# Value product of a hybrid decoder step: three matmuls a chunk from a common buffer of mixed and own tokens, instead of four

## The chip, the cores and the metric

One Trainium2 chip, all 8 cores, each running the same program on its own share of the tokens. The metric is device time in microseconds of the slowest core.

## The reference, cut to what matters

One inference step of two layers: differential attention, SwiGLU, a pooling mixer, SwiGLU. The change lies in the attention of layer 0. With u the normalised rows, per head h:

```python
q, k, v = split(u @ w_qkv)                  # v: 8 heads of 256 columns; D_MODEL = 2048
p = softmax(scores)                         # two sub-heads, causal ALiBi
a = p[:, :, 0] - lam * p[:, :, 1]
out = a @ v                                 # for cached keys: a @ v_past, added
o = rmsnorm(out, subln_g) * (1 - lam_init)
h += o.reshape(b, t, D_MODEL) @ w_o
# new_v (the v rows themselves) is an output as well
```

The kernel doesn't compute v for all tokens. It forms `a @ u` per head (the *mixed* tokens, 2048 wide) and multiplies that by the value weights, which gives `a @ v`; the *own* tokens of the core times the same weights give the v rows that are put out.

## The kernel before, in words

Each core holds R0 = 56 token rows: 8 of one sample, 47 of the prompt (32 of its own and 15 before them) and one more row. All f32 operands are split into a high part (rounded to fp32r) and a low part (the rest), and products are made of those parts. A stationary operand of TensorE therefore holds 2 x 56 = 112 columns, [high | low], and is multiplied with the high and with the low part of the weights; the two halves of the result are added later by a *fold*.

**Units.** Weights and cache pages come as units of 128 x 2048 f32 (1 MiB) into slots of SBUF. SP issues the weights (L767) and POOL the pages by indirect DMA (L803), each strictly in order, and each waits (`wait_slot`) until the slot's former unit has been used. A unit has two halves of 1024 columns: ACT writes the high part (`split_hi`, L869) into one of four buffers `highs`, DVE the low part in place (`split_lo`, L1063), and PE's matmul on that half counts up `half_used`. The split of a half is ordered ("ahead") behind the step four halves earlier, and waits until PE has finished that one.

**Order.** The list ATTENTION, written out by generators, is walked by PE, ACT and DVE alike; each does its part of every entry, in that order. `_plan_stream` gives each unit its slot from that list. Nine slots serve this stretch: seven plain ones and two that are regions with another use first or last (PROB_SLOT, TURN_SLOT, and at the end OWN_SLOT, the two MIXED_SLOTS and VALUE_SLOT).

**The stretch of the change** (`walk_values`): MIXING gives the pages whose cached values are multiplied ahead of and between the four `x_half` entries, in which PE forms the mixed tokens of four chunks each (L1664, L1668) and ACT and DVE write their high and low parts to `mixed` (L990, L1272). Then come 16 value units v: head v // 2, eight of the 16 chunks each. `v_half (v, k)` is four chunks; a chunk has four matmuls of 256 columns (L1689): own tokens `xq` and mixed tokens `mixed`, each with high and low weights, into two PSUM banks. Halves of the pages 6 to 15 (`page_half`, L1593) stand between the value halves of units 0 to 9. After every second unit ACT takes the own rows from PSUM (L997) and DVE the mixed ones (L1281); one unit later PE folds them (`v_fold`, L1697) and ACT writes `v_own` and `oT` (L1004). Behind page 15 ACT and DVE copy the page result (`past_rows`, L1011 and L1307) and PE turns it in four steps (`past_out`, L1605) among the halves of units 10 and 11. At the end stand the norms over heads, group 0 (heads 0 to 5) among units 12 to 14: `head_square` and `head_sum` (L1324, L1614), ACT's root (L883, with a table load), `head_rate` on DVE (L1086 to L1334), `head_split` (L1018, L1340), then the output projection "wo" (L1454).

A unit whose slot is another's waits for that one: the wo units 8 and 9 of the stream take the slots of value unit 15 and of wo unit 0.

Of the kernel before, what the change touches and what calls it, by code (L numbers as in the profile page):

```python
# [24 lines left out]
P = 128  # L25
# [58 lines left out]
TAIL_KEY = 10  # L84
MIXING = ((0, 1), (2,), (3, 4), (5,))
MIXING_PAGES = sum(len(pages) for pages in MIXING)
# [116 lines left out]
def walk_values():  # L203
# [14 lines left out]
    for n, pages in enumerate(MIXING):  # L218
        for page in pages:
            for k in range(2):  # L220
                yield "page_half", (page, k)
                yield "ahead", 0
        yield "x_half", (n // 2, n % 2)
        yield "ahead", 0
    past = [(NPAGE - MIXING_PAGES + i // 2, i % 2) for i in range(4)]
    for v in range(DC):
# [78 lines left out]
def _plan_stream():  # L305
# [52 lines left out]
def _plan_banks():  # L358
    count, signals = [0] * 8, [0] * 8

    def turn(use, bank):
        TURN[use] = (bank, count[bank])
        count[bank] += 1
        signals[bank] += use[0] not in ("own", "mixed")
        SIGNAL[use] = signals[bank]
# [13 lines left out]
    for order_n, order in enumerate((ATTENTION, walk_out())):  # L379
        for what, n in order:  # L380
# [5 lines left out]
            elif what == "score":  # L386
                turn((what, n), 4 + n % 2)
            elif what == "new_score":
                turn((what, n), 4)
            elif what == "probs_turn":  # L390
                turn((what, n), n % 2)
            elif what == "p_score":
                turn((what, n), 6)
            elif what == "x_half":
                for c in range(8 * n[0] + KG * n[1], 8 * n[0] + KG * n[1] + KG):
                    turn(("px", c), PX_BANKS[c % 4])
            elif what == "p_turn":
                turn((what, n), 7)
            elif (what, n) == ("past_out", 0):
                turn((what, n), 5)  # L400
            elif what == "head_sum":
                turn((what, n), 4 + n)
            elif what == "v_half" and n[0] % 2 == n[1] == 0:
                turn(("own", n[0] // 2), n[0] // 2 % 2)
                turn(("mixed", n[0] // 2), 6 + n[0] // 2 % 2)
            elif what == "v_fold":
                turn((what, n), n % 2)
    turn(("mean", "gu0"), 6)
# [101 lines left out]
def build_program():  # L510
# [154 lines left out]
    def sem(name):  # L665
# [27 lines left out]
              "y_stored"))  # L693
    v_step = sem("v_step")
    k_own_set, state_set, last_set = map(sem, ("k_own_set", "state_set", "last_set"))
# [23 lines left out]
    with es, nc.Block() as block:  # L719
# [7 lines left out]
        def wait_free(engine, use):  # L727

            b, k = TURN[use]
            engine.wait_ge(free[b], k + 1)  # L730

        def wait_slot(engine, item):

# [3 lines left out]
            if kind == "home":  # L737
                if at == TURN_SLOT:
                    wait_full(engine, ("px", DC - 1))
                elif at == PROB_SLOT:  # L740
                    wait_full(engine, ("past_out", 0))
                elif at in MIXED_SLOTS + [OWN_SLOT]:
                    engine.wait_ge(half_used, halves_n(("w", U_WO - 1), 1))
# [112 lines left out]
        def _(act):  # L856
# [68 lines left out]
            def attention(what, n):  # L925
# [66 lines left out]
                elif what == "v_out":  # L992
                    act.wait_ge(half_used, halves_n(("w", U_V + 2 * n + 1), 1))
                    if n >= 4:
                        wait_full(act, ("v_fold", n - 4))
                    bank, _ = TURN["own", n]
                    act.activation(rows[n % 4][0:2 * R0, 0:VD], ps[bank][0:2 * R0, 0:VD], ACT.Copy)\  # L997
                        .then_inc(free[bank], 1)
                elif what == "v_folded":
                    src, done = wait_full(act, ("v_fold", n))  # L1000
                    if n == 0:
                        act.wait_ge(k_stored, 16)
                    for to, at in ((v_own, 0), (oT, 2 * R0)):
                        inst = act.activation(to[:, 2 * n:2 * n + 2, :], src[:, at:at + 2 * R0]  # L1004
                                              .rearrange("p (e t) -> p e t", e=2), ACT.Copy)
                    inst.then_inc(done, 1)
                elif what == "past_rows":

# [43 lines left out]
        def _(dve):  # L1052
# [138 lines left out]
            def attention(what, n):  # L1191
# [76 lines left out]
                elif what == "x_half":  # L1268
                    for c in range(8 * n[0] + KG * n[1], 8 * n[0] + KG * n[1] + KG):
# [5 lines left out]
                            op1=ALU.subtract).then_inc(done, 1)  # L1275
                elif what == "v_out":
                    dve.wait_ge(half_used, halves_n(("w", U_V + 2 * n + 1), 1))
                    if n >= 4:
                        wait_full(dve, ("v_fold", n - 4))
                    bank, _ = TURN["mixed", n]  # L1280
# [132 lines left out]
        def _(pe):  # L1413
# [121 lines left out]
            def attention(what, n):  # L1535
# [134 lines left out]
                elif what == "v_half":  # L1670
                    v, k = n
                    h, u = v // 2, U_V + v
                    own, both = TURN["own", h][0], TURN["mixed", h][0]
                    if v % 2 == k == 0:
                        take(("own", h))
                        take(("mixed", h))
# [4 lines left out]
                    if h == 0:  # L1681
                        for c in range(first, first + KG):
                            wait_free(pe, ("px", c))
                    for c in range(first, first + KG):
                        at = VD * (c - first)
                        parts = highs[(half - 1) % SPLIT][:, at:at + VD], lows(slot, HALF * k + at, HALF * k + at + VD)
                        for bank, tokens in ((own, xq[:, c, :]), (both, mixed[:, c, h, :])):
                            for part, w in enumerate(parts):
                                mm = pe.matmul(ps[bank][0:2 * R0, 0:VD], tokens, w, start=(c == 0 and part == 0),  # L1689
                                               stop=(c == DC - 1 and part == 1))  # L1690
                    mm.then_inc(half_used, 1)
                elif what == "v_fold":
                    out, done = take((what, n))
                    wait_free(pe, ("own", n))
                    wait_free(pe, ("mixed", n))
# [99 lines left out]
```

## Time and profile before

| | us |
|---|---|
| three runs, median | 1286.2 (1280.82 to 1316.35) |
| the profiled execution | 1289.39 |
| its span on the slowest core (core 1) | 1287.8 |
| its spans on all cores | 1270.8 to 1287.8 |
| mean granted TensorE clock by core | 0.949 to 0.958 |

Times in the profile are us from the first instruction of core 1; the time of an execution is 1.6 us longer than its span. PE is TensorE's matmuls, DVE VectorE, ACT ScalarE, POOL GpSimd, SP the queue that issues most transfers. The granted clock is a share of 2.4 GHz; it has two levels here, 1.0 and 0.5, so a number between is a mean over a stretch. Durations of single matmuls overlap; their cost is the step from one start to the next.

### The profile page before, as it was taken

The numbers are of one execution on the slowest core, as the hardware profiler recorded it, in microseconds if no ns is written. First come the engines' busy times: TensorE is split into PE (matmuls) and PEld (weight loads), VectorE is DVE, ScalarE is ACT, GpSimd is POOL, SyncE is SP. The second block draws the span as 40 slices with busy tenths as digits, with TensorE's granted clock in tenths as the row PEclk, the third lists the DMA queues.
The fourth block names the chain that finished last, engine by engine and source line by source line (L and its number), as shares of the span: only waits on it lengthen the run. The fifth ranks groups of instructions, "written<-read, shape, count | busy, mean of one in ns | idle before, by whom it ended". The sixth has DMA issues, their size and how long they took to land.

```text
span 1287.8 us, 18481 instructions; the slowest of 8 cores (1270.8 to 1287.8 us)
## 1 busy us (share of the span) xinstructions
PE 1059.6 (82%) x5686; PEld 731.3 (57%) x5686; DVE 966.0 (75%) x1048; ACT 823.9 (64%) x992; POOL 122.9 (10%) x108
## 2 busy tenths in 40 slices
PE   6699999799987899877777777757998777777776
PEld 5499989789985656445444544435544444343333
DVE  6965566388748899777777778777998777777776
ACT  5555444376746688767766766646887666776664
POOL 0601111112100200000100000012000000000000
PEclk9699999899989999999999899978999999999998
DMA  9867687459978999999999999999999999999992
GB/s 284 292 227 237 220 273 245 150 200 309 340 244 272 338 342 336 336 339 340 336 337 338 339 336 340 335 338 311 336 339 335 337 334 337 336 335 337 336 334 90
DMA packets 54253, 390.16 MB, mean 303 GB/s; under 512 B 6208, under 2 KB 6224, under 8 KB 7216
## 3 DMA queue, kind: packets, MB, share of 16 engines
q1 hardware_dynamic: 49072, 354.09, 81.8%
q0 software_dynamic: 4944, 34.85, 8.2%
q8 instruction: 50, 0.82, 0.2%
q14 instruction: 43, 0.35, 0.1%
q10 hardware_dynamic: 144, 0.05, 0.0%
HBM read 387.47 MB, written 1.49 MB: 302 GB/s over the span
## 4 chain that ended last, share of the span: by engine, by line
PE 38%; DMA 34%; DVE 9%; SPq 7%; ACT 6%; issue 5%; POOL 0%; ACTq 0%; DVEq 0%; POOLq 0%
DMA raw<-wgu 18%; PE ps L1454 14%; DMA raw<-wdn 13%; PE ps L1516 8%; SPq L767 7%; DVE low L1063 6%; ACT highs L869 5%; PE ps L1689 4%; DMA raw<-wpool 3%; PE ps L1551 2%; PE ps L1593 2%; PE ps L1664 1%; PE ps L1465 1%; PE ps L1531 1%; PE ps L1431 1%
## 5 line engine op out<-in xcount | busy, mean ns | idle before, releaser
L1063 DVE TENSOR_TENSOR low<-raw,highs 128x1024 fp32r<-128x1024 f32 x700 | 843.7, 1250 | 241.9 <-ACT highs L869 239.2
L869 ACT ACTIVATE highs<-raw 128x1024 fp32r<-128x1024 f32 x700 | 704.6, 1051 | 291.3 <-DMA raw<-wgu 87.9
L1454 PE MATMUL ps<-highs,xs 128*112 128x512 f32 (+1 forms) x784 | 331.0, 422 | 116.0 <-DVE low L1063 93.4
L1454 PE MATMUL ps<-low,xs 128*112 128x512 f32 (+1 forms) x784 | 313.0, 399 | 0.0
L1454 PEld LDWEIGHTS ps<-highs,xs 128*112 128x112 f32 (+1 forms) x784 | 128.7, 164 | 281.3 <-issue 251.4
L1454 PE MATMUL ps<-highs,hid 128*112 128x512 f32 (+1 forms) x352 | 149.1, 424 | 64.0 <-DVE low L1063 63.6
L1454 PEld LDWEIGHTS ps<-low,xs 128*112 128x112 f32 (+1 forms) x784 | 129.9, 166 | 31.6 <-issue 2.1
L1454 PE MATMUL ps<-low,hid 128*112 128x512 f32 (+1 forms) x352 | 141.2, 401 | 0.0
L1454 PEld LDWEIGHTS ps<-highs,hid 128*112 128x112 f32 (+1 forms) x352 | 57.8, 164 | 142.6 <-issue 128.8
L1516 PE MATMUL ps<-xhi,highs 128*128 128x280 f32 x256 | 77.6, 303 | 0.0
L834 POOL TENSOR_TENSOR hid<-hid,hid 128x224 fp32r<-128x224 f32 (+1 forms) x22 | 29.0, 1320 | 504.3 <-ACT hid L1035 504.3
L1516 PE MATMUL ps<-xlo,highs 128*128 128x280 f32 x256 | 74.8, 292 | 0.0
L1516 PE MATMUL ps<-xhi,low 128*128 128x280 f32 x256 | 74.7, 292 | 0.0
L1465 PEld LDWEIGHTS ps<-cst,rows 112*128 112x128 f32 (+1 forms) x512 | 63.3, 191 | 6.9 <-issue 3.0
L1454 PEld LDWEIGHTS ps<-low,hid 128*112 128x112 f32 (+1 forms) x352 | 58.3, 166 | 14.5 <-issue 0.7
L1465 PE MATMUL ps<-cst,rows 112*128 112x56 f32 (+1 forms) x512 | 61.9, 273 | 1.9 <-ACT rows L903 1.8
L903 ACT ACTIVATE rows<-ps 112x512 f32<-112x512 f32 (+1 forms) x60 | 35.4, 590 | 36.0 <-PE ps L1454 35.6
L1516 PEld LDWEIGHTS ps<-xhi,highs 128*128 128x128 f32 x256 | 48.5, 189 | 0.5
L1516 PEld LDWEIGHTS ps<-xlo,highs 128*128 128x128 f32 x256 | 48.5, 189 | 0.4
L1516 PEld LDWEIGHTS ps<-xhi,low 128*128 128x128 f32 x256 | 48.3, 189 | 0.0
L959 ACT ACTIVATE keyT<-ps 128x512 f32<-128x512 f32 x32 | 18.9, 592 | 40.7 <-PE ps L1551 40.7
L1454 PE MATMUL ps<-highs,xq 128*112 128x512 f32 x64 | 31.2, 487 | 15.4 <-DVE low L1063 15.4
(175 smaller groups left out, 976.9 us busy)
## 6 DMA issues: line engine op xcount, KB each, us to landing
raw<-wgu SPq DMA_DIRECT2D x176, 1024.0 KB, 33.1
raw<-wdn SPq DMA_DIRECT2D x88, 1024.0 KB, 34.1
raw<-wkv SPq DMA_DIRECT2D x32, 1024.0 KB, 7.5
raw<-wq SPq DMA_DIRECT2D x16, 1024.0 KB, 14.1
raw<-wo SPq DMA_DIRECT2D x16, 1024.0 KB, 10.4
raw<-wpool SPq DMA_DIRECT2D x4, 1024.0 KB, 33.1
x_rows<-x SPq DMA_DIRECT2D x4, 560.0 KB, 7.9
raw<-x_units SPq DMA_DIRECT2D x2, 1024.0 KB, 6.2
```

The costliest lines, as they stand in the source:

```text
L767: sp.dma_start(raw[slot][:, :], weight(u) if kind == "w" else x_units[u])\
L834: pool.tensor_tensor(hids[layer][:, at, r:2 * r], hid[:, 0:KG * r].rearrange("p (c t) -> p c t", c=KG), hids[layer][:, at, 0:r].bitcast(F3 ...
L869: act.activation(highs[(n - 1) % SPLIT][:, :], raw[slot][:, HALF * k:HALF * k + HALF], ACT.Copy)\
L903: act.activation(rows[n % 4][0:r, :], ps[block_bank(n)[0]][0:r, :], ACT.Copy).then_inc(y_out, 1)
L959: act.activation(keyT[i % 2][:, BW * g:BW * g + BW], src[:, :], ACT.Copy).then_inc(done, 1)
L1063: dve.tensor_tensor(lo, raw[slot][:, HALF * k:HALF * k + HALF], hi.bitcast(F32), ALU.subtract)\
L1454: mm = pe.matmul(ps[bank][0:2 * r, :], stationary[:, c0 + c, :], w, start=(k == 0 and c == 0 and part == 0), stop=(k == last and c == KG - ...
L1465: mm = pe.matmul(out[:, at:at + r], rows[y % 4][0:2 * r, P * c:P * c + P], folds[l][0:2 * r, :], start=True, stop=True)
L1516: mm = pe.matmul(ps[b][:, 0:KEYS], w, rhs[:, c, :], start=(c == 0 and n == 0), stop=(c == DC - 1 and n == 2))
L1551: mm = pe.transpose(out[:, P * e:P * e + P], src[:, at:at + P], ident)
L1593: mm = pe.matmul(ps[2 + 2 * k + c][:, :], probsT[:, page, :], w, start=(page == 0 and part == 0), stop=(page == NPAGE - 1 and part == 1))
L1689: mm = pe.matmul(ps[bank][0:2 * R0, 0:VD], tokens, w, start=(c == 0 and part == 0), stop=(c == DC - 1 and part == 1))
```

## The change

The 112 columns of a stationary operand are no longer the two parts of one kind of token, but one part of both kinds. `pair[e]` holds, for eight chunks, [mixed high | own high | mixed low | own low]. A chunk then takes three matmuls: high tokens with high weights, high tokens with low weights, low tokens with high weights; the product of low with low is left out. All accumulate in one bank ("both"), and mixed and own rows come out one under the other, so that the fold becomes a plain turn with the identity, two matmuls instead of four.

The own tokens are copied to both buffers once, the mixed tokens of the head for each unit: `stage v` for even v on ACT into `pair[0]` (which lies on the region `xs`), for odd v on DVE into `pair[1]` (on TURN_SLOT). Stages 0 and 1 stand behind the last `x_half`; stage v + 1 stands behind the first half of unit v. PE waits for the copy at the first half of each unit. The first `stage` branch below is ACT's, the second DVE's, the last two pieces are PE's `v_half` and `v_fold`. DVE's eviction of the mixed rows is gone; ACT's takes both. Page 5 moves behind the last `x_half`. OWN_SLOT becomes a slot of the stream after stages 0 and 1 (`xq` has been copied), TURN_SLOT only at the end.

```diff
-MIXING = ((0, 1), (2,), (3, 4), (5,))
+MIXING = ((0, 1), (2,), (3, 4), (), (5,))
...
+        if n < KG:
+            yield "x_half", (n // 2, n % 2)
+            yield "ahead", 0
+        if n == KG - 1:
+            yield "stage", 0
+            yield "stage", 1
...
         if v == DC - 3:
             yield "head_sum", 0
+        if 0 < v < DC - 1:
+            yield "stage", v + 1
         yield "v_half", (v, 1)
...
-    homes = {PROB_SLOT: place["past_out", 3], TURN_SLOT: place["x_half", (1, 1)], OWN_SLOT: last, VALUE_SLOT: last + 6}
+    homes = {PROB_SLOT: place["past_out", 3], TURN_SLOT: last, OWN_SLOT: place["stage", 1], VALUE_SLOT: last + 6}
...
+    pair = [place(f"pair{e}", [P, DC // 2, 4, R0], F32R, at) for e, at in enumerate((xs_at, turned_at))]
...
+        def wait_stage(engine, v):
+            if v < 2:
+                wait_full(engine, ("px", DC - 1))
+                for c in range(DC // 2 * v, DC // 2 * v + DC // 2):
+                    wait_free(engine, ("px", c))
+            else:
+                engine.wait_ge(half_used, halves_n(("w", U_V + v - 2), 1))
...
+                elif what == "stage" and n % 2 == 0:
+                    wait_stage(act, n)
+                    if n == 0:
+                        act.activation(pair[0][:, :, 1::2, :], by_part(xq[:, 0:DC // 2, :]), ACT.Copy)
+                    act.activation(pair[0][:, :, 0::2, :], by_part(mixed[:, 0:DC // 2, n // 2, :]), ACT.Copy)\
+                        .then_inc(staged_act, 1)
...
                 elif what == "head_split":
                     a, b = HEAD_GROUPS[n]
                     act.wait_ge(xn_set, 4 + 2 * n + 2)
+                    act.wait_ge(half_used, halves_n(("w", U_V + DC - 2), 1))
...
-                elif what == "v_out":
...
-                    dve.tensor_scalar(rows[n % 4][0:2 * R0, VD:2 * VD], ps[bank][0:2 * R0, 0:VD], 1.0, None,
-                                      ALU.mult).then_inc(free[bank], 1)
+                elif what == "stage" and n % 2:
+                    wait_stage(dve, n)
+                    if n == 1:
+                        dve.tensor_scalar(pair[1][:, :, 1::2, :], by_part(xq[:, DC // 2:DC, :]).bitcast(F32), 1.0,
+                                          None, ALU.mult)
+                    dve.tensor_scalar(pair[1][:, :, 0::2, :], by_part(mixed[:, DC // 2:DC, n // 2, :]).bitcast(F32),
+                                      1.0, None, ALU.mult).then_inc(staged_dve, 1)
...
+                    if k == 0:
+                        pe.wait_ge((staged_act, staged_dve)[v % 2], h + 1)
...
-                        for bank, tokens in ((own, xq[:, c, :]), (both, mixed[:, c, h, :])):
-                            for part, w in enumerate(parts):
-                                mm = pe.matmul(ps[bank][0:2 * R0, 0:VD], tokens, w, start=(c == 0 and part == 0),
-                                               stop=(c == DC - 1 and part == 1))
+                        for n, (part, w) in enumerate(((0, parts[0]), (0, parts[1]), (1, parts[0]))):
+                            tokens = pair[v % 2][:, c % (DC // 2), 2 * part:2 * part + 2, :]
+                            mm = pe.matmul(ps[bank][0:2 * R0, 0:VD], tokens.rearrange("p k t -> p (k t)"), w,
+                                           start=(c == 0 and n == 0), stop=(c == DC - 1 and n == 2))
...
-                    for f in range(4):
-                        mm = pe.matmul(out[:, R0 * f:R0 * f + R0], rows[n % 4][0:2 * R0, P * f:P * f + P],
-                                       folds[0][0:2 * R0, :], start=True, stop=True)
+                    for f in range(2):
+                        mm = pe.matmul(out[:, 2 * R0 * f:2 * R0 * f + 2 * R0], rows[n % 4][0:2 * R0, P * f:P * f + P],
+                                       ident[0:2 * R0, 0:2 * R0], start=True, stop=True)
```

## Rows read from the trace of the kernel before

**Rows 1.** The page's chain that ended last, largest pieces by line.

```profile
DMA raw<-wgu 18%; PE ps L1454 14%; DMA raw<-wdn 13%; PE ps L1516 8%; SPq L767 7%; DVE low L1063 6%; ACT highs L869 5%; PE ps L1689 4%; DMA raw<-wpool 3%; PE ps L1551 2%; PE ps L1593 2%; PE ps L1664 1%; PE ps L1465 1%; PE ps L1531 1%; PE ps L1431 1%
```

**Rows 2.** Windows, core 1: busy us per engine, granted clock, DMA share, GB/s.

```profile
293.00:353.00 60.00, 60.00 (x434) 56.23 (x435) 48.45 (x45) 41.98 (x53) 11.04 (x7) 1.00 0.99 326
353.00:365.00 12.00, 10.24 (x66) 10.14 (x65) 6.10 (x7) 4.73 (x8) 0.00 (x0) 0.75 0.99 322
365.00:378.00 13.00, 11.47 (x96) 11.25 (x94) 6.35 (x8) 5.87 (x8) 0.00 (x0) 0.97 0.77 230
378.00:392.00 14.00, 13.22 (x92) 12.60 (x92) 9.10 (x12) 6.30 (x10) 0.00 (x0) 0.88 0.59 194
392.00:412.00 20.00, 12.28 (x55) 8.39 (x56) 16.58 (x23) 12.84 (x17) 1.17 (x2) 1.00 0.87 270
515.00:705.00 190.00, 147.95 (x601) 88.93 (x599) 146.24 (x131) 133.12 (x152) 12.26 (x8) 1.00 1.00 338
```

**Rows 3.** Waits of SP's queue: us in total, times, longest.

```profile
SPq L750 <- PE ps L1689: 89.0, 16, 8.2
```

**Rows 4.** Timeline of SP's issues around the first wo units: start, us.

```profile
391.65 0.33 SPq L767 DMA_DIRECT2D raw<-wo  x1
...
396.57 3.38 SPq L767 DMA_DIRECT2D raw<-wo  x5
```

**Rows 5.** Chain in order of time, three value halves: start, us.

```profile
350.15 1.89 PE ps L1689 x16
...
358.45 3.03 PE ps L1689 x16
...
362.99 3.31 PE ps L1689 x16
```

**Rows 6.** Timeline of PE: start, us of one, in brackets idle before and its releaser.

```profile
292.86 0.34 PE L1689 MATMUL ps<-highs,xq 128*112 128x256 f32 x1 [0.87 <-DVE mixed L1272]
...
343.49 0.99 PE L1697 MATMUL ps<-cst,rows 112*128 112x56 f32 x8
...
351.86 0.40 PE L1593 MATMUL ps<-highs,probsT 128*128 128x512 f32 x1
...
352.79 0.28 PE L1689 MATMUL ps<-highs,xq 128*112 128x256 f32 x1
...
357.42 1.03 PE L1605 MATMUL ps<-cst,past 128*128 128x8 f32 x8 [1.76 <-DVE past L1307]
...
378.35 1.47 PE L1614 MATMUL ps<-sq,ones 128*128 128x336 f32 x4 [1.88 <-DVE sq L1324]
...
394.42 0.46 PE L1454 MATMUL ps<-highs,xs 128*112 128x512 f32 x1 [2.85 <-DVE xs L1340]
```

**Rows 7.** Groups by form of ACT and DVE: shapes, count, busy us, mean ns.

```profile
L869 ACT ACTIVATE highs<-raw 128x1024 fp32r<-128x1024 f32 x85 | 86.3, 1054 | 32.6 <-PE ps L1689 28.4 <-PE ps L1454 2.4 <-PE ps L1593 1.3
...
L1018 ACT ACTIVATE xs<-xn 128x672 fp32r<-128x672 f32 x1 | 0.8, 763 | 2.0 <-DVE xn L1334 2.0
...
L1063 DVE TENSOR_TENSOR low<-raw,highs 128x1024 fp32r<-128x1024 f32 x83 | 98.2, 1222 | 28.3 <-ACT highs L869 28.2
...
L1340 DVE TENSOR_TENSOR xs<-xn,xs 128x672 fp32r<-128x672 f32 x1 | 0.8, 850 | 0.0
...
L1340 DVE TENSOR_TENSOR xs<-xn,xs 128x224 fp32r<-128x224 f32 x1 | 0.4, 386 | 0.0
...
L1148 DVE TENSOR_SCALAR h<-x_rows 128x224 f32<-128x224 f32 x4 | 1.1, 272 | 0.0
```

**Rows 8.** Timeline of POOL: issue of the cache page behind page 5's slot.

```profile
287.49 1.18 POOL L803 DMA_INDIRECT raw<-cache_v,rows_of_page  x1 [8.72 <-PE ps L1593]
```

**Rows 9.** Timeline of ACT and DVE in the norm of head group 0.

```profile
380.51 1.28 ACT L883 ACT_TABLE_LOAD   x1 [2.89 <-DVE ms L1078]
...
385.87 2.24 DVE L1086 RECIPROCAL rate<-rate 128x336 f32<-128x336 f32 x1
...
391.05 2.35 DVE L1063 TENSOR_TENSOR low<-raw,highs 128x1024 fp32r<-128x1024 f32 x2
```

More of the change, by code:

```diff
@@ L222, in walk_values @@
                 yield "ahead", 0
-        yield "x_half", (n // 2, n % 2)
-        yield "ahead", 0
+        if n < KG:
[4 more added lines that the diff above has]
+            yield "stage", 1
     past = [(NPAGE - MIXING_PAGES + i // 2, i % 2) for i in range(4)]
@@ L363, in turn @@
         count[bank] += 1
-        signals[bank] += use[0] not in ("own", "mixed")
+        signals[bank] += use[0] != "both"
         SIGNAL[use] = signals[bank]
@@ L403, in _plan_banks @@
             elif what == "v_half" and n[0] % 2 == n[1] == 0:
-                turn(("own", n[0] // 2), n[0] // 2 % 2)
-                turn(("mixed", n[0] // 2), 6 + n[0] // 2 % 2)
+                turn(("both", n[0] // 2), n[0] // 2 % 2)
             elif what == "v_fold":
-                turn((what, n), n % 2)
+                turn((what, n), 6 + n % 2)
     turn(("mean", "gu0"), 6)
@@ L730, in wait_free, with by_part @@
             engine.wait_ge(free[b], k + 1)
+        def wait_stage(engine, v):
[5 more added lines that the diff above has]
+                engine.wait_ge(half_used, halves_n(("w", U_V + v - 2), 1))
+        def by_part(rows_hi_lo):
+            return rows_hi_lo.rearrange("p c (k t) -> p c k t", k=2)
         def wait_slot(engine, item):
@@ L737, in wait_slot @@
             if kind == "home":
-                if at == TURN_SLOT:
-                    wait_full(engine, ("px", DC - 1))
+                if at == OWN_SLOT:
+                    engine.wait_ge(staged_act, 1)
+                    engine.wait_ge(staged_dve, 1)
                 elif at == PROB_SLOT:
                     wait_full(engine, ("past_out", 0))
-                elif at in MIXED_SLOTS + [OWN_SLOT]:
+                elif at in MIXED_SLOTS + [TURN_SLOT]:
                     engine.wait_ge(half_used, halves_n(("w", U_WO - 1), 1))
@@ L995, in attention @@
                         wait_full(act, ("v_fold", n - 4))
-                    bank, _ = TURN["own", n]
+                    bank, _ = TURN["both", n]
                     act.activation(rows[n % 4][0:2 * R0, 0:VD], ps[bank][0:2 * R0, 0:VD], ACT.Copy)\
@@ L1002, in attention @@
                         act.wait_ge(k_stored, 16)
-                    for to, at in ((v_own, 0), (oT, 2 * R0)):
-                        inst = act.activation(to[:, 2 * n:2 * n + 2, :], src[:, at:at + 2 * R0]
-                                              .rearrange("p (e t) -> p e t", e=2), ACT.Copy)
+                    by_chunk = src[:, 0:4 * R0].rearrange("p (e x) -> p e x", e=2)
+                    for to, k in ((oT, 0), (v_own, R0)):
+                        inst = act.activation(to[:, 2 * n:2 * n + 2, :], by_chunk[:, :, k:k + R0], ACT.Copy)
                     inst.then_inc(done, 1)
+                elif what == "stage" and n % 2 == 0:
[4 more added lines that the diff above has]
+                        .then_inc(staged_act, 1)
                 elif what == "past_rows":
@@ L1672, in attention @@
                     h, u = v // 2, U_V + v
-                    own, both = TURN["own", h][0], TURN["mixed", h][0]
+                    bank = TURN["both", h][0]
                     if v % 2 == k == 0:
-                        take(("own", h))
-                        take(("mixed", h))
+                        take(("both", h))
                     half = halves_n(("w", u), k)
@@ L1680, in attention @@
                     first = 8 * (v % 2) + KG * k
-                    if h == 0:
-                        for c in range(first, first + KG):
-                            wait_free(pe, ("px", c))
+                    if k == 0:
+                        pe.wait_ge((staged_act, staged_dve)[v % 2], h + 1)
                     for c in range(first, first + KG):
@@ L1693, in attention @@
                     out, done = take((what, n))
-                    wait_free(pe, ("own", n))
-                    wait_free(pe, ("mixed", n))
-                    for f in range(4):
-                        mm = pe.matmul(out[:, R0 * f:R0 * f + R0], rows[n % 4][0:2 * R0, P * f:P * f + P],
-                                       folds[0][0:2 * R0, :], start=True, stop=True)
+                    wait_free(pe, ("both", n))
+                    for f in range(2):
+                        mm = pe.matmul(out[:, 2 * R0 * f:2 * R0 * f + 2 * R0], rows[n % 4][0:2 * R0, P * f:P * f + P],
+                                       ident[0:2 * R0, 0:2 * R0], start=True, stop=True)
                     mm.then_inc(done, 1)
```

6 lines of the change are left out of this document (1 added, 5 removed).

## The prediction

> **What bounds the kernel now.** I read the page's chain first. Its largest pieces are landings of the feed-forward weights: wgu 18%, then wdn [rows 1]. Then the windows of the slowest core: from 515 us on the 16 DMA engines are full (share 1.00, 338 GB/s) while PE works 148 of 190 us [rows 2]. So from there the end is the end of the weight stream, and whatever is done earlier counts only by when that stream runs. A unit of 128x2048 f32 is 1.049 MB; at 338 GB/s it takes 3.10 us.
>
> The value phase has two halves. From 293 to 353 us, ten value units alternate with ten cache pages: PE is busy for all of the 60 us and the DMA share is 0.99, so two limits lie almost on each other. From 353 to 412 us the engines are not full: 0.99, 0.77, 0.59 and 0.87, which leaves 0.1 + 3.0 + 5.7 + 2.6 = 11.4 us unused [rows 2]. SP's waits say why: 89.0 us, 16 times, for a slot that value matmuls (L1689) still read [rows 3]. The last two of its issues in this stretch show it best: one wo unit is issued at 391.65, when value unit 15 is done, the next at 396.57, when the first wo unit has been multiplied, and four more follow at once, for whose slots nothing is left to wait but one further unit [rows 4]. From there on the stream doesn't stop. The change is therefore worth what it moves that restart (396.57 us), and at most the 11.4 us.
>
> **The change part by part.**
>
> *Matmuls.* A half of a value unit is four chunks with four matmuls each; 16 take 1.89 us, 0.118 each [rows 5]. Dropping one in four removes 128 of 512: 15.1 us of PE at the full clock. This is the gross term; the rest is how much of it reaches 396.57.
>
> *Entry.* Page 5 moves behind the last x_half, the units 0 and 1 of the copies come after it. Before, PE waited 0.87 us for mixed and began at 292.86 [rows 6]. Now it needs ACT's last eviction, one split (1.05), then two copies of 896 elements. ACT's 672 take 0.76 and its 1024 take 1.05 [rows 7], 0.83 ns an element, so 0.95 us each: some 3.5 us after the last x_half, against 1.9 us of page 5 (eight matmuls at (352.79 - 351.86) / 4 = 0.23 us [rows 6]) that cover it. PE waits about 1.7 instead of 0.87: 0.8 lost. POOL's queue is moved too: the page issued at 287.49 [rows 8] waits for page 5's slot and now goes some 5 us later, with all pages queued behind it, and the next waits for both copies. Its data are split a good iteration later, so I add 0.4 (0 to 1.4). Entry: -1.2 (-2.2 to 0). SP's unit behind the last x_half goes 1.9 us earlier; the engines catch that.
>
> *Ten iterations with pages.* Now 59.93 us from 292.86 to 352.79 [rows 6], 5.99 each. PE's new content: 24 x 0.118 + 8 x 0.23 + a quarter us of folds (the old fold, four matmuls in eight records, takes 0.99 us once in two iterations [rows 6]; two wide ones should take half, an estimate) = 4.93. DVE: eight splits of 1.22 us [rows 7] and one copy per two iterations. No row shows this copy. DVE's nearest, 224 f32 in SBUF times a constant, takes 0.27 [rows 7]: four of them give 1.09, the upper bound. Two-operand rows, 0.39 at 224 and 0.85 at 672, have a fixed part of 0.16 [rows 7]; with it the copy streams 224 in 0.11, so 896 in 0.62, the lower bound. I take 0.85, the middle. DVE then needs (8 x 1.22 + 0.85) / 2 = 5.3 per iteration if never idle; its spacing in pairs is a little under that. The copy also stands in DVE's order behind two splits: from the end of a unit's first half 2.1 us of ACT, 1.2 of DVE, then the copy, 4.2 to 4.6 us, against 3.8 of PE work until it is needed: 0.4 to 0.8 per pair. So 5.25 each, between 4.93 (PE alone) and 5.6 (every wait in full): 7.4 us gained (3.9 to 10.6). ACT adds half a copy to four splits and small evictions, about 4.8: no bound. DVE's eight evictions of the mixed rows go, from beside its splits; that makes room for the copy, nothing more.
>
> The Trainium skill, "VectorE: DVE Perf Modes", section "Mode 2×_2P — use both read ports for one tensor", says that a single-source f32 instruction with both ends in SBUF can use both read ports and give two results a cycle, a two-operand one not. The 0.27 against 0.39 us at 224 elements agrees. By it the copy is at the lower bound, and the ten iterations would gain about 1 us more.
>
> *Unit 10 to the first head sum* (352.79 to 378.35 [rows 6]). Six halves save 0.47 us each, 2.8; two of them ran at the lower clock (3.03 and 3.31 against 1.89 [rows 5]) and save more; the fold saves 0.4. Against it: PE's wait at 357.42 for DVE's copies of the page result [rows 6] hangs on ACT and DVE, not on PE, and grows by about 0.9. The wait for copy 13 behind unit 12's split costs PE about 1.2, but beside the fold and squares that the head sum waits for anyway. +3.0 (1.5 to 4.0).
>
> *First head sum to first wo unit* (378.35 to 394.42 [rows 6]). Nothing is gained here, and three waits are new. Copy 14 sits on ACT behind the table load and the root (380.51 [rows 9]), ahead of the eviction and the split for which DVE's reciprocal waits: 0 to 1.1 lost. Copy 15 sits on DVE behind the head's rate, a block from the reciprocal at 385.87 to the splits at 391.05 [rows 9]. Before, unit 15 was multiplied beside that block, and wo began 3.4 us after it. Now unit 15 waits for block, one split (1.22) and copy (0.85) and then needs 2 x 1.41: 4.9 us after it, 1.5 lost. PE is idle there for some 6 us, and its clock may fall: unit 15 and the first wo unit would then cost 0 to 2.3 more. I take -2.5 (-4.9 to -1.5). Queued behind those waits: the wo matmuls, and through them the slots. The old unit-14 wait that head_split now makes on ACT costs nothing: the split just ahead of it waits for the same half.
>
> *Sum.* -1.2 + 7.4 + 3.0 - 2.5 = 6.7: wo starts at 387.7. Unit 15 now ends just there, so the slots of unit 15 and of the first wo unit come free together, and their transfers stand in a row: the restart is 387.7 + 3.1 = 390.8, against 396.57. That is 5.8 us. Is the stream there by then? From 293 on 29 units stand ahead of that slot (3 in hand, 12 in pairs, 14 weights): 293 + 29 x 3.10 = 383. Yes: the slot still ends last, by under 5 us. Number of slots: OWN_SLOT replaces TURN_SLOT and the other way round, no change. The profiled execution took 1289.4 us (span 1287.8), and would take 1283.6. The median shown is 1286.2: 1280.4 us.
>
> **The rivals.**
> A, the whole saving arrives: waits at the copies hide, and PE is ahead enough that the engines never stop; capped at 11.4 us: 1274.8. For it: DVE's and ACT's idle time in the page half (48 and 42 of 60 us busy [rows 2]). Against: copy 15 behind the head's rate.
> B, the DMA engines feed the page half: 20 units need 62.0 us, PE took 59.9, so its gain there becomes waiting. What is left is -1.2 + 3.0 - 2.5 and the 1 us of the handover: 1.7 us slower, 1287.9. For it: share 0.99 [rows 2]. Against: SP waits for PE there, not PE for landings [rows 3], and eight units ahead are 25 us of stock, of which a 1 us deficit per iteration uses ten.
> C, slower: waiting for copies, PE loses its clock. The rows show the fall: after the 1.76 us wait at 357.42 a half takes 3.31 us [rows 5, 6] and the window's granted clock is 0.75 [rows 2], the 1.2 GHz level for part of it. An iteration at that level costs about 9.9 (twice 4.93) for 5.25, so little more than one of them eats the 5.8 us, and four make 1299. Against it: 515 to 705 us, with PE idle for a fifth, kept 1.00 [rows 2].
> The Trainium skill, "TensorE: Matmul & The Clock Gate", section "HAM oscillation — how this bites in real kernels", tells of matmul bursts that wait for data and start slow each time. The row at 362.99 agrees for one such wait; the windows with short waits don't show it.
>
> **How the numbers follow.** Forecast 0.50, own range 1276 to 1284.5 (gains of 2 to 10, the bounds of the terms not all at one end). A 0.18, B 0.20, C 0.12. The range runs from below A, 1270, to above B, 1292, leaving out most of C. A gain over 2% (about what a measurement of this kernel can tell from no change) would need 25.7 us, more than twice the unused DMA time: 0.01. Slower by over 2%: C with more than six iterations, 0.03. Within 2%: 0.96.
>
> **What the profile after would show.** 384 value matmuls at 0.118 us; pairs of iterations of 10.5 us (9.9: A; 12.4: B); DMA share still under 0.9 somewhere in 375 to 392; unit 15 starting only after the head's rate, wo about 5 us behind it; the five wo issues in a row at about 390; the rest shifted by equal amounts. I am wrong if the clock falls in the page half, if PE waits there for landings, or if the stream gives its lead back behind 412 us.

## The result, and the profile after

The changed kernel takes 1295.9 us, median of eight runs (1289.18 to 1324.8), against 1286.45 for the kernel before beside it: a ratio of 1.0086 with an interval of 1.0064 to 1.0108. It is slower by some 0.9%, where a gain of 5.8 us was forecast, and it lies above the range that was given. Repeated later with more runs of the kernel before beside it, it gave 1.0071 (1.0046 to 1.0096). In some executions of any kernel the cores of one die run at a lower clock and the time is some per cent longer; ratios and stretches here leave such executions or cores out. The profiled execution took 1295.33 us, its slowest core is core 4 with a span of 1293.8 us.

The page's chain that ended last, the line that answers to [rows 1]:

```profile
DMA raw<-wdn 18%; DMA raw<-wgu 15%; PE ps L1481 13%; PE ps L1543 8%; SPq L787 6%; DVE low L1090 5%; ACT highs L889 5%; PE ps L1714 3%; DMA raw<-wpool 2%; PE ps L1578 2%; PE ps L1620 1%; PE ps L1492 1%; PE ps L1691 1%; PE ps L1558 1%; PE ps L1458 1%
```

The bound is the same, the stream of weights. The value matmuls lost one point of it, and the end is still later. Windows of core 4, in the columns of [rows 2]:

```profile
293.00:353.00 60.00, 50.16 (x336) 44.19 (x336) 49.55 (x47) 46.37 (x59) 8.56 (x7) 1.00 0.99 326
353.00:365.00 12.00, 9.09 (x50) 8.80 (x49) 6.93 (x8) 5.46 (x10) 0.00 (x0) 0.71 1.00 341
365.00:378.00 13.00, 11.68 (x75) 11.49 (x74) 5.72 (x7) 5.65 (x8) 0.00 (x0) 0.74 0.74 270
378.00:392.00 14.00, 8.45 (x50) 7.47 (x48) 8.83 (x13) 7.30 (x10) 0.00 (x0) 0.88 0.56 178
392.00:412.00 20.00, 15.49 (x69) 12.20 (x70) 14.11 (x16) 11.44 (x16) 1.17 (x2) 0.83 0.65 217
515.00:705.00 190.00, 150.17 (x617) 91.17 (x616) 146.52 (x132) 134.75 (x154) 12.32 (x8) 1.00 1.00 337
```

From 293 to 353 us PE is busy for 50 of 60 us where it was busy for all of them, and the DMA engines move the same 326 GB/s. The work was taken out and came back as waiting. From 392 to 412 the DMA share is 0.65 (0.87 before): the weight stream restarts later. From 515 us on the window reads as before (337 for 338 GB/s).

What PE waited for from 296 to 350 us, core 4 (us in total, times, longest):

```profile
PE ps L1714 <- DVE pair L1308: 6.9, 4, 2.5
PE ps L1714 <- ACT pair L1031: 2.4, 3, 1.4
```

That is 9.3 us, all of it for the copies; from 293 to 353 PE stood still for 9.8 in all. PE's timeline, in the columns of [rows 6]: the first value matmul, the page's result, one value matmul from each of the two clock levels, the first head sum, units 14 and 15 and the first wo matmul:

```profile
293.56 0.34 PE L1714 MATMUL ps<-highs,pair 128*112 128x256 f32 x1 [1.64 <-ACT pair L1031]
...
353.19 0.32 PE L1714 MATMUL ps<-highs,pair 128*112 128x256 f32 x1
...
354.64 0.60 PE L1721 MATMUL ps<-cst,rows 112*128 112x112 f32 x4
358.15 1.85 PE L1632 MATMUL ps<-cst,past 128*128 128x8 f32 x8 [2.91 <-DVE past L1334]
359.85 0.53 PE L1714 MATMUL ps<-highs,pair 128*112 128x256 f32 x1
...
362.53 1.71 PE L1632 MATMUL ps<-cst,past 128*128 128x8 f32 x8
...
379.42 1.37 PE L1641 MATMUL ps<-sq,ones 128*128 128x336 f32 x4 [0.80 <-DVE sq L1351]
...
384.36 0.34 PE L1714 MATMUL ps<-highs,pair 128*112 128x256 f32 x1 [2.16 <-ACT pair L1031]
...
393.75 0.53 PE L1714 MATMUL ps<-highs,pair 128*112 128x256 f32 x1 [4.35 <-DVE pair L1308]
...
398.99 0.40 PE L1481 MATMUL ps<-highs,xs 128*112 128x512 f32 x1
```

The page half ends at 353.19, as late as before. Behind the wait of 2.91 us a value half of twelve matmuls takes 2.68 us (359.85 to 362.53): that is the lower of the clock's two levels, since at the upper one the half at 351 us stepped by 0.118 us and took 1.41. Unit 15 starts behind a wait of 4.35 us and takes 5.24 us for its 24 matmuls, again at the lower level. The first wo unit follows at 398.99, where the kernel before had 394.42 on its slowest core [rows 6]. SP's issues answer to [rows 4]:

```profile
399.23 0.33 SPq L787 DMA_DIRECT2D raw<-wo  x1
401.08 2.61 SPq L787 DMA_DIRECT2D raw<-wo  x5
```

The restart is at 401.08 instead of 396.57. As the prediction had it, the two issues stand almost in a row, 1.9 us apart; only both came 10 to 12 us later than forecast. What SP waited for, in the columns of [rows 3], the value matmuls and the copy that now frees a slot:

```profile
SPq L770 <- PE ps L1714: 93.8, 16, 9.4
...
SPq L758 <- ACT pair L1031: 13.8, 1, 13.8
```

The copies themselves (count, shortest, median and longest in ns, first and last start, shapes), which [rows 7] could only bound:

```profile
L1031 ACT ACTIVATE pair<-mixed x8: 930/934/938, 292.5 to 383.3; 128x896 fp32r<-128x896 f32 x8
```

```profile
L1308 DVE TENSOR_SCALAR pair<-mixed x8: 619/620/807, 293.5 to 393.0; 128x896 fp32r<-128x896 f32 x8
```

And DVE in the norm of head group 0, answering to [rows 9]: reciprocal, the rest of the block, one split, copy 15 at 392.99, and only then PE's 393.75.

```profile
386.68 2.24 DVE L1113 RECIPROCAL rate<-rate 128x336 f32<-128x336 f32 x1
...
390.89 1.05 DVE L1361 SCALAR_TENSOR_TENSOR xn<-oT,small,rate 128x336 f32<-128x336 f32 x2
391.85 1.22 DVE L1090 TENSOR_TENSOR low<-raw,highs 128x1024 fp32r<-128x1024 f32 x1
392.99 0.62 DVE L1308 TENSOR_SCALAR pair<-mixed 128x896 fp32r<-128x896 f32 x1
```

The table below has means over the eight cores of one profiled execution per kernel: from PE's timeline the start of unit 0, the length of the page half (to the value half behind the last page), from there to the first head sum, from there to the first wo matmul and its start; from the windows the idle time of the DMA engines, (1 - share) x length. The ratio is that of the timed runs, each against the kernel before on its own chip. The chip is not the same for all rows; in three profiles of the changed kernel, unedited, the page half took 58.4 to 59.7 us.

| kernel | ratio | unit 0 | page half | to head sum | to wo | wo | DMA idle 257-293 | 353-425 |
|---|---|---|---|---|---|---|---|---|
| before | 1 | 293.1 | 59.9 | 23.8 | 15.2 | 392.0 | 14.9 | 10.4 |
| after | 1.0086 | 293.9 | 59.7 | 26.1 | 19.3 | 399.1 | 17.3 | 17.0 |
| after, timed again | 1.0071 | 293.6 | 58.4 | 24.8 | 19.0 | 395.8 | 17.3 | 15.8 |
| half pages | (one run) | 293.3 | 55.6 | 23.5 | 19.1 | 391.6 | 21.2 | 16.1 |
| copies early | 1.0029 | 293.7 | 57.7 | 25.4 | 15.2 | 392.1 | 16.1 | 9.9 |
| last two copies early | 1.0033 | 293.3 | 59.3 | 25.3 | 15.0 | 392.9 | 16.9 | 12.8 |
| three matmuls, no copies | 0.9992 | 292.9 | 55.6 | 25.4 | 15.2 | 389.0 | 15.3 | 10.6 |
| copies and page result early | 0.9996 | 293.6 | 57.7 | 22.5 | 15.2 | 389.0 | 16.2 | 7.4 |
| before, page result early | 0.9976 | 292.7 | 59.9 | 22.7 | 15.1 | 390.5 | 15.0 | 10.6 |
| three, page result early | 0.9969 | 292.9 | 55.5 | 22.8 | 15.3 | 386.5 | 14.9 | 7.8 |
| half pages, copies early | (one run) | 293.3 | 51.3 | 25.7 | 15.3 | 385.6 | 22.5 | 13.6 |
| half pages, three, no copies | (one run) | 293.0 | 54.0 | 23.9 | 15.5 | 386.4 | 20.7 | 14.4 |

### The profile page after: what moved, and what is told of

It reads as the page before. It is cut to its first block, busy times and chain, and to the rows that moved or that the text cites. A ratio compares the mean times of both kernels' runs of the same rounds, so it can differ in the third digit from the quotient of the medians.

```text
span 1293.8 us, 18178 instructions; the slowest of 8 cores (1279.9 to 1293.8 us)
## 1 busy us (share of the span) xinstructions
PE 1050.2 (81%) x5526; PEld 718.6 (56%) x5526; DVE 966.2 (75%) x1049; ACT 829.2 (64%) x1001; POOL 118.9 (9%) x108
## 4 chain that ended last, share of the span: by engine, by line
DMA 36%; PE 35%; DVE 9%; ACT 7%; SPq 6%; issue 6%; POOL 0%; ACTq 0%; DVEq 0%; POOLq 0%
DMA raw<-wdn 18%; DMA raw<-wgu 15%; PE ps L1481 13%; PE ps L1543 8%; SPq L787 6%; DVE low L1090 5%; ACT highs L889 5%; PE ps L1714 3%; DMA raw<-wpool 2%; PE ps L1578 2%; PE ps L1620 1%; PE ps L1492 1%; PE ps L1691 1%; PE ps L1558 1%; PE ps L1458 1%
## 5 line engine op out<-in xcount | busy, mean ns | idle before, releaser
L1714 PE MATMUL ps<-highs,pair 128*112 128x256 f32 x256 | 59.1, 313 | 18.8 <-DVE pair L1308 12.6
L1481 PEld LDWEIGHTS ps<-low,hid 128*112 128x112 f32 (+1 forms) x352 | 58.6, 166 | 14.4 <-issue 0.9
L1714 PEld LDWEIGHTS ps<-highs,pair 128*112 128x112 f32 x256 | 44.8, 199 | 23.5 <-issue 23.0
```

What stands on the lines that cost most here:

```text
L1481: mm = pe.matmul(ps[bank][0:2 * r, :], stationary[:, c0 + c, :], w, start=(k == 0 and c == 0 and part == 0), stop=(k == last and c == KG - ...
L1714: mm = pe.matmul(ps[bank][0:2 * R0, 0:VD], tokens.rearrange("p k t -> p (k t)"), w, start=(c == 0 and n == 0), stop=(c == DC - 1 and n == 2))
```

## The experiments

Two explanations stood against each other for the page half, which kept its 60 us: the copies come too late, or the pages and weights land no faster. For the stretches behind it the suspects were copy 15 behind the head's rate, the page's result, and the slots that come free later at the entry.

**Half of the page bytes.**

```diff
+                if g >= NPAGE:
+                    pool.memset(raw[slot][:, HALF:UNIT], 1.0).then_inc(blank, 1)
...
-                    out=raw[slot][:, :], out_offset=None, in_=cache[g // NPAGE],
+                    out=raw[slot][:, 0:HALF] if g >= NPAGE else raw[slot][:, :], out_offset=None,
+                    in_=cache[1].rearrange("r (k c) -> (r k) c", k=2) if g >= NPAGE else cache[0],
```

> The changed kernel, with value pages that bring only 1024 of 2048 columns (the first half, from other rows; GpSimd fills the second half with ones), so part of the value result is left out. Half the page bytes make 1.5 units per iteration of the page half, 4.65 us of DMA instead of 6.2. Theory D (the DMA engines feed the page half, 59.6 us as a mean of the cores): it falls to 51 to 54 us. Theory W (PE is held by waits for copies queued behind splits): it stays at 59 to 60. Both: from unit 10 to the first head sum about 26 us, from there to wo about 19, as in the changed kernel.

Measured: 1283.51 us in one run, page half 55.6 us on the mean, 4.1 less than in the changed kernel. That lies between what the two theories expected. So landings are a limit there, and not the only one: PE's own content is 49.3 us by the prediction's count. What is gained in the half is still there at the start of wo, 391.6, though copy 15 keeps the stretch from head sum to wo at 19.1 us.

**All copies one unit earlier**, and **the last two alone**.

```diff
-        if 0 < v < DC - 1:
-            yield "stage", v + 1
         yield "v_half", (v, 1)
         if v % 2:
             yield "v_out", v // 2
+            if v < DC - 2:
+                yield "stage", v + 2
         yield "ahead", 0
         if v % 2 == 0 and v:
             yield "v_folded", v // 2 - 1
+        if v % 2 == 0 and v < DC - 2:
+            yield "stage", v + 2
```

> The changed kernel with every copy from 2 on made one unit earlier: DVE's right behind the unit before it on the same buffer, ahead of the next split, ACT's behind the split that waits for the same half. W: the page half falls from 59.6 to 52 to 54 us, and the whole runs in about 1278 us. D: it stays at 59 to 60. Both: unit 10 to head sum comes back from 26 to 22 or less, head sum to wo from 19.3 to 15, so by D wo starts near 390 us and the whole takes 1281 to 1288, level with the kernel before.

```diff
-        if 0 < v < DC - 1:
+        if 0 < v < DC - 3:
             yield "stage", v + 1
...
+            if v == DC - 3:
+                yield "stage", v + 2
...
+        if v == DC - 4:
+            yield "stage", v + 2
```

> The changed kernel with only copies 14 and 15 made one unit earlier, so that unit 15 no longer waits for the head's rate. Both theories: page half as in the changed kernel (59.6), head sum to wo from 19.3 back to 15 to 16, without the fall of the clock in unit 15. If the loss of 10 us comes from this wait, 4 of them come back: about 1290; if it comes from elsewhere, the time stays at 1295.

Measured: 1.0029 (1.001 to 1.0049) with all copies early, 1.0033 (1.002 to 1.0047) with copies 14 and 15 early. The two are alike, so the other copies are worth nothing that these runs can tell, though they shorten the page half by 1.6 us. The last two take the stretch from head sum to wo from 19 us to 15.0, as in the kernel before, and some 0.4% off the time (1.0071 to 1.0033, on two chips). That is about half of what the change costs; the intervals leave room for a small part of it as well as for nearly all. Two expectations failed: the page half with early copies lies between the theories, and the stretch to the head sum stayed at 25.4 us, where 22 or less was expected.

With the copies early, PE in the page half waits for something else. Core 4, 296 to 350 us, PE's waits and then ACT's:

```profile
PE ps L1622 <- DVE low L1092: 2.4, 4, 1.0
PE ps L1716 <- DVE low L1092: 1.5, 3, 0.5
```

```profile
ACT highs L891 <- DMA raw<-cache_v,rows_of_page: 6.2, 6, 1.8
ACT highs L891 <- DMA raw<-wkv: 3.8, 5, 1.2
```

No wait for a copy is left. PE waits for splits, and ACT, which makes their first step, waits 10.0 us for units that have not landed.

**Three matmuls without any copy.**

```diff
-                            for part, w in enumerate(parts):
+                            for part, w in enumerate(parts[:1] if bank == own else parts):
...
```

> The kernel before with three matmuls a chunk by leaving out own tokens times low weights (the own value rows lose that part); nothing is copied, nothing waits anew. It is PE's saving alone. D: the page half stays at 59 to 60 us although PE needs 49 to 50; after it, unit 10 to head sum falls from 24 to about 21, so the whole gains 2 to 4 us: 1281 to 1284. W: the page half falls to 50 and the whole gains up to the 10 us that the DMA engines stood idle: about 1275.

Measured: 0.9992 (0.9976 to 1.0008). This is the change's saving on PE, but for the cheaper fold, with none of its costs, and it is worth nothing that these runs can tell. Both theories had expected a gain. The page half takes 55.6 us, the 4.3 us gained there are partly given back before the head sum (25.4 for 23.8 us), and the DMA engines' idle time behind the page half is as before. ACT, and PE behind the splits, now wait for pages that have not landed. Core 4, 296 to 350 us:

```profile
PE ps L1593 <- DVE low L1063: 2.7, 4, 1.0
```

```profile
ACT highs L869 <- DMA raw<-cache_v,rows_of_page: 9.3, 5, 2.4
```

**The changed kernel again.** No edit.

> The changed kernel itself, once more, beside the three that follow. Both theories: 1.008 to 1.009 of the kernel before; page half 58 to 61 us, unit 10 to head sum 26, head sum to wo 19.3.

Measured: 1298.46 us, median of four runs, too few for a ratio. Its profile repeats two of the first one's stretches (page half 59.5, head sum to wo 18.9); unit 10 to the head sum took 24.4 us, where 26 was expected.

**The page's result earlier**, with early copies, with page 5 moved back besides, and in the kernel before alone. The edit, in all three:

```diff
             yield "page_half", (page, 1)
+            if page == NPAGE - 1:
+                yield "past_rows", 0
             yield "ahead", 0
-        if page == NPAGE - 1:
-            yield "past_rows", 0
```

> All copies one unit earlier, and ACT's and DVE's copies of the page result ahead of the two splits behind which they stood. Theory C (TensorE's clock falls because PE waits some 3 us at the first turn of the page result): the wait falls to about 1 us, the granted clock from 356 to 378 us rises from 0.7 to over 0.9, unit 10 to head sum falls from 25.4 to 20 to 21 us, and the whole goes from 1.003 to 0.998 to 1.000 of the kernel before. Theory N (the clock falls there with any leaner stretch, whatever the wait): the clock stays near 0.7, that stretch at 24 to 26 us, and the time at 1.003.

For the second, `MIXING` went back to what it was, and `page_full` got three more semaphores:

```diff
-MIXING = ((0, 1), (2,), (3, 4), (), (5,))
+MIXING = ((0, 1), (2,), (3, 4), (5,))
```

> As e6, and page 5 back ahead of the last x_half, so that no page's slot comes free later than in the kernel before (one page now waits for the copies instead, and nothing of PE's covers the first copies). If the rest of the loss comes from the slots that come free later at the entry: DMA idle time from 257 to 293 us falls from 16 to 17 to about 15 us, the first value unit starts some 2 us later, the page half takes 2 us less, and the time is 1 to 3 us below e6. If the cover was worth more: 1 to 3 us above e6.

> Control: the kernel before with only the copies of the page result ahead of the two splits. C: the clock from 356 to 378 us goes from 0.93 to 1.0, unit 10 to head sum from 24 to 21, the whole to 0.998. N: no change, 1.000.

Measured: 0.9996 (0.9976 to 1.0016), 1.0008 (0.9991 to 1.0025), and 0.9976 (0.996 to 0.9992). Copying the page's result ahead of the next split instead of behind it shortens PE's wait. On core 4 of the kernel before it was 1.76 us, now:

```profile
354.47 1.03 PE L1605 MATMUL ps<-cst,past 128*128 128x8 f32 x8 [0.63 <-DVE past L1307]
```

With it the stretch to the head sum is 22.7 us for 23.8 in the kernel before, and 22.5 for 25.4 with early copies. It is worth 0.2% in the one and 0.3% in the other. The kernel before with this single edit, 1276.8 us against 1279.2, beats both kernels, and beside it the changed kernel with early copies and the same edit gains nothing (0.9996 for 0.9976). The clock did not do what theory C expected. From 356 to 378 us the mean of the cores is 0.80 with early copies (0.71 without the edit, over 0.9 expected), where PE's wait only fell to 1.9 us, and 0.93 in the kernel before, the same as without the edit (1.0 expected). So the 1.1 us that the kernel before gains in this stretch agree with the wait, shorter by 1.1 us, and not with a faster clock.

Moving page 5 back where it was brought nothing that shows (1.0008 for 0.9996). It did bring back the transfers' time at the entry. On cores 0 to 3 the DMA engines idle 15.1 us from 257 to 293 us, where they idled 16.7 without this edit and 15.2 in the kernel before; but unit 0 starts 2.2 us later there. So the place of page 5 does bear on that idle time, and getting it back this way is worth nothing.

**The PE saving together with the earlier page result.** Both edits above on the kernel before.

> The kernel before with two edits: three matmuls a chunk without any copy (the own tokens lose their product with the low weights, so the v rows are less exact) and the page result copied ahead of the next split. Before measured 1279.2 us on the last chip, the second edit alone 0.9976 of it, the first alone 0.9992. Theory S (what PE saves in the page half is spent on waiting for pages and weights, 3.10 us a unit, and only the stretch behind it counts): page half 55 to 56 us, from there to the first head sum 23 to 24.5, first wo matmul at 386 to 388 us, and the ratio is the product of the two, 0.9955 to 0.9985. Theory P (the saving was there, and the wait ahead of the page result with the slower clock behind it took it): with that wait shorter the saving arrives in full, first wo matmul at 385 or earlier and a ratio under 0.995.

Measured: 0.9969 (0.9951 to 0.9986); the two parts alone multiply to 0.9968. The first wo matmul (386.5) and the page half (55.5) are as theory S expected. The shorter wait did not release a saving that had been held up: three matmuls are worth 0.07 to 0.08% with it and without it, which intervals of about 0.16% either way cannot tell from nothing.

**Both limits taken away**, and **half pages without copies**. Edits as above.

> The changed kernel with every copy one unit earlier, and the value pages bringing half their columns (GpSimd fills the other half with ones, so the page part of the attention is wrong): both suspects of the page half taken away at once. With half pages alone the page half took 55.5 us, with early copies alone 57.7. Theory S (two limits, late copies and landings): 50.5 to 53.5, from PE's 49.3 and DVE's 53 if it is never idle, and PE waits for splits that wait for no DMA. Rival (a limit that neither touches, as ACT's and DVE's order): 55 or more again.

> The kernel before with three matmuls a chunk, no copies (own tokens without their product with the low weights), and half-filled value pages (the page part of the attention is wrong). Without the copies alone the page half took 55.6 us. Theory S: with half of the page bytes gone PE or DVE sets it, 49.5 to 52.5 us. Rival (DVE and ACT set the 55.6, landings don't): 55 or more, and ACT doesn't wait for landings in it.

Measured: page halves of 51.3 us (51.25 to 51.38 on the eight cores) and 54.0 us (52.4 to 55.5). The first fell as expected: of 8.4 us that the page half of the changed kernel has above this, half pages alone take 4.1, early copies alone 2.0, both together all. Core 4, 293 to 344 us:

```profile
293.00:344.00 51.00, 50.09 (x334) 44.01 (x335) 48.16 (x46) 46.15 (x59) 15.25 (x14) 1.00 0.93 305
```

PE is busy for 50.1 of 51 us, and its only wait there is the one for the first copy, ahead of unit 0. So the content that the prediction counted (4.93 us an iteration) is nearly reached, at 5.13, when copies and landings are both out of the way. The second missed its expectation on seven of the eight cores. The trace says why: on every core ACT still waits for one page, 3.4 to 5.0 us, and PE behind it for 1.5 to 3.1. Core 4, 296 to 346 us, ACT's wait and PE's:

```profile
ACT highs L874 <- DMA raw<-cache_v,rows_of_page: 3.4, 1, 3.4
PE ps L1598 <- DVE low L1068: 1.5, 1, 1.5
```

Without this wait of PE the mean would be 51.7 us, close to the 51.3 with early copies. So what is left there is a landing too, and not a limit of ACT's and DVE's order.

**The changed kernel, timed.** No edit.

> The changed kernel unchanged, to have its ratio beside the experiments on one chip. If what it loses is in its program (late copies, entry) the ratio lies in 1.005 to 1.011 on this chip too, as on the first (1.0086), and the first wo matmul at 396 to 400 us. If the first result belonged to that chip: under 1.004.

Measured: 1.0071 (1.0046 to 1.0096). The loss belongs to the program.

## Why the prediction was wrong

**The failing step is that of the ten iterations with pages:** +7.4 us were entered, 0.2 came (59.9 to 59.7 us; 5.97 an iteration for 5.25). Both halves of its working failed. The waits for copies, priced at 0.4 to 0.8 us a pair, took 9.3 us in seven waits on core 4, up to 2.5 us each. And behind them stood rival B, which had been set aside because SP waits for PE there and eight units of stock would last. The answer was in the window that was read [rows 2]: 326 GB/s over 60 us are 19.6 MB or 18.7 units, while the half consumes 20. Read that way, it was living on its stock already, at 3.22 us a unit and not 3.10. Twenty units at that pace are 64.3 us; three matmuls without copies came down to 55.6 and then waited for landings. So the stock lent 8.7 us, an estimate from these rates: 2.7 units and not eight. A wait of the issuing queue for PE says that slots are full or in flight; it doesn't say that the units have landed. What is more, DMA engines that are full through a stretch move no byte earlier when PE leaves it earlier. The saving could only have counted as less idle time behind 353 us, and in the version without copies that idle time stayed at 10.6 us for 10.4.

**Unit 10 to head sum:** +3.0 forecast, -2.3 measured (23.8 to 26.1; -1.0 in the repeat). The rise of the wait at the page's result was priced well: 0.9 us entered, 1.15 measured (1.76 to 2.91 us on the slowest cores). What was not priced is that the saving of 0.47 us a half holds only while the clock stays where it was, and more of the halves behind that wait ran at the lower level: 2.68 us for twelve matmuls, where sixteen at the upper level took 1.89. In the window 356 to 378 us the mean granted clock over the cores is 0.93 before and 0.69 after (0.77 in the repeat). Here are the slowest cores, core 1 before and core 4 after, the clock third from the end:

```profile
356.00:378.00 22.00, 19.05 (x136) 18.86 (x136) 9.88 (x12) 7.61 (x12) 0.00 (x0) 0.84 0.85 263
```

```profile
356.00:378.00 22.00, 18.52 (x105) 18.36 (x106) 10.30 (x12) 8.11 (x13) 0.00 (x0) 0.69 0.85 298
```

Rival C had this fall and put it in the page half, whose clock stayed at 1.00 on the slowest core. What brings it about is not shown. The kernels with three matmuls and full pages all stand at 0.69 to 0.81 in this window, with waits from 1.4 to 3.1 us; those with four stand at 0.93, with waits of 1.76 and of 0.63. So three matmuls had the lower mean even where their wait was the shorter one, which speaks for the leaner work rather than for the wait; no run separates the two.

**Head sum to wo:** -2.5 forecast, -4.1 measured, inside the bounds (-4.9 to -1.5). The chain was as described, with copy 15 last behind the rate. The clock term, 0 to 2.3, came in at its upper end: unit 15 took 5.24 us for 2.8. The Trainium skill, "TensorE: Matmul & The Clock Gate", section "HAM oscillation — how this bites in real kernels", tells of bursts that start slow behind each wait for data; the rows at 393.75 and 359.85 agree. The row at 384.36 does not: behind a wait of 2.16 us unit 14 starts at the upper level, 0.118 us a matmul, and falls to the lower one in the middle of its first half.

**Entry:** unit 0 starts 0.8 us later, forecast 1.2. But the term was a time of PE, and the transfers lost more: POOL's page is issued at 290.66 for 287.49 [rows 8], and the DMA engines idle 17.3 us from 257 to 293 for 14.9. The prediction had seen the page go later, by some 5 us, and entered 0.4 for it.

```profile
290.66 0.94 POOL L823 DMA_INDIRECT raw<-cache_v,rows_of_page  x1 [11.96 <-PE ps L1691]
```

**The sum** by the same steps is then -0.8 + 0.2 - 2.3 - 4.1 = -7.0: wo starts at 399.1 instead of 392.0, where 387.7 was forecast on the slowest core's scale. The ratio says 11.0 us (0.0086 x 1286). The idle time of the DMA engines grew by 6.6 us from 353 to 425 us and by 2.4 at the entry, 9.0 in all, and from 425 to 705 us they idle for less than 0.2 us in either kernel, so the stream gets none of it back there. The last 2 us are not accounted for.

**Right:** 384 value matmuls, at 0.118 us each on the upper clock level; ACT's copy (0.93 for 0.95); wo last, set by copy 15; the two restarting issues close together; nothing changed from 515 us on. The DVE copy cost 0.62 us, the lower of its two bounds, for 0.85 taken. The Trainium skill, "VectorE: DVE Perf Modes", section "Mode 2×_2P — use both read ports for one tensor", gives such a copy two results a cycle, which is that lower bound; the row agrees. It would have moved the forecast by 1 us the wrong way, since the copy's place in the order costs, not its length.

Shown by runs: the two limits of the page half, the price of the last two copies (0.4%), that of the page result's place (0.2 to 0.3%), and that the PE saving by itself is worth nothing that can be told from noise. Not shown: that the idle time at the entry costs its 2.4 us. With early copies, moving page 5 back returned what was left of it, and no time; reassigning the slots was not tried.

## What to carry to other kernels

Before crediting work taken off an engine, divide the bytes that its stretch consumes by the rate that the windows show there; if that time is longer than the stretch, it lives on stock, and a faster engine only empties it. A new copy ahead of a consumer is priced by what stands before it in its engine's order: the same copies one unit earlier gave back about half of the loss. And a saving counted at the full clock should be tried at the lower level too, wherever the trace shows a wait ahead of it.

## What the runs showed of the hardware

The same wait doesn't give the same clock. In the version with three matmuls and the early page result, PE waits 1.37 us for the page's result on core 0 and on core 1; here are that wait on PE's timeline, core 0 and then core 1:

```profile
354.35 1.03 PE L1605 MATMUL ps<-cst,past 128*128 128x8 f32 x8 [1.37 <-DVE past L1307]
```

```profile
350.85 1.44 PE L1605 MATMUL ps<-cst,past 128*128 128x8 f32 x8 [1.37 <-DVE past L1307]
```

And the window 356 to 378 us, granted clock third from the end, in the same order:

```profile
356.00:378.00 22.00, 19.65 (x151) 18.75 (x150) 12.42 (x15) 11.38 (x16) 0.00 (x0) 0.92 1.00 346
```

```profile
356.00:378.00 22.00, 19.65 (x103) 18.94 (x103) 9.43 (x11) 7.91 (x13) 0.00 (x0) 0.66 0.85 286
```

Core 0 keeps the upper level for most of the window and reaches the head sum 19.25 us after the page half, core 1 runs at the lower level and takes 27.09. Across the eight cores of this one execution the stretch is 19.2 us on four and 25.5 to 27.1 on the other four. So the length of the wait alone doesn't decide it. What does was not settled. A change that moves this stretch by a few us is thus measured against a spread of 8 between cores.
